# A two-layer decoder trunk: paired memory chunks, an unscaled first softmax, sums and turns in other places, and an end shared by two engines

### Which function is being tuned?

```python
# D=1024, 512 tokens, 256 memory rows; every sub-layer: x <- x + w * rmsnorm(f(rmsnorm(x)))
def rmsnorm(x, g):
    return x * lax.rsqrt(jnp.mean(x * x, axis=-1, keepdims=True) + 1e-6) * g

def mem_xattn(h, m, wq, wkv, wo):           # 4 heads of 128; m = rmsnorm(mem)
    q = h @ wq
    k, v = split(m @ wkv)
    p = softmax(q k^T * 128 ** -0.5)
    return (p v) @ wo

def diff_mixer(q, k, v, lam, ...):          # 4 heads, two softmaxes each
    p = masked_softmax(q k^T * scale + bias)
    a = p[:, 0] - lam_full * p[:, 1]
    return rmsnorm(a v, subln) * (1 - lam_init)

# layer 0: swiglu, NSA + DSA mixer, mem_xattn, swiglu
# layer 1: swiglu, MLA + diff mixer, mem_xattn, swiglu
```

### What does the change do?

1. The memory's eight k and v units go to PSUM in pairs, two units of 256 columns to one bank; one VectorE operation takes a pair out, after chunks 3 to 6 of the seam instead of 0 to 3.
2. In the whole-chunk seams VectorE makes the low part from a second copy of the high part in PSUM, which ScalarE writes. The squares lie in buffers of their own, without a ring, and most post-norm squares in PSUM.
3. The first softmax of each differential pair is not scaled: its sum multiplies the second one's coefficient, and the root of the norm behind it gets the squared sum times 1e-6 in place of 1e-6.
4. In the halved seams the sums and turns stand earlier in TensorE's stream, the second half's root operations are placed by a table, and ScalarE's last copy comes a step after its square.
5. The end (s = 8) is shared: VectorE takes chunks 0, 2, 4, 6, 7, GpSimd 1, 3, 5 (ScalarE applies their gains).
6. The memory norm's sum and turn come one unit later in the output projection.

```diff
-                            if half == 1 and k == 3:
+                            if half == 1 and k == 1:
                                 half_sums(s + 1, 0)
-                            if half == 1 and k == 12:
+                            if half == 1 and k == 8:
                                 turn_half(s + 1, 0)
...
                     for k in range(R):
                         if half == 0:
                             pe.wait_ge(split_done, u0 + k + 1)
-                            pe.wait_ge(chunk_out, c0 + k - R + 1)
+                            pe.wait_ge(chunk_out, c0 - 2 * X_HEADS + 2 * k + 2)
                         for c in range(4 * half, 4 * half + 4):
+                            pe.wait_ge(hi_done, SPLIT[f"pre{s}"] + c + 1)
                             pe.wait_ge(lo_done, SPLIT[f"pre{s}"] + c + 1)
...
                 for k in range(1, KC):
-                    if k == R:
+                    if k == R + 1:
                         key = ("mem", mem)
                         pe.wait_ge(sq_added, ADD[key] + 7)
                         sums(mem_sum, MT, True, True).then_inc(stat_done, 1)
-                    if k == R + 1:
+                    if k == R + 2:
                         turn_r(("mem", mem), MT)
...
                     for k in MEM_SHARES[share]:
-                        u, c = UNIT[f"xkv{mem}"] + k, CHUNK[f"xkv{mem}"] + k
-                        chunk_of_unit(u, c, u % R, c % R, mem_hi, mem_lo, MEM)
+                        u, c = UNIT[f"xkv{mem}"] + k, CHUNK[f"xkv{mem}"] + k // 2
+                        pe.wait_ge(split_done, u + 1)
+                        pe.wait_ge(chunk_out, c - R + 1)
+                        for t in range(KC):
+                            mm = product(c % R, u % R, t, mem_hi[:, t, :], mem_lo[:, t, :], t == 0, t == KC - 1,
+                                         MEM, MEM * (k % 2))
+                        mm.then_inc(unit_done, 1)
...
                 for c in range(KC):
                     act.wait_ge(x_done, X0[s] + c + 1)
+                    if c:
+                        act.wait_ge(lo_done, SPLIT[f"pre{s}"] + c)
                     g = G_PRE + KC * s + c
+                    act.activation(hi_whole, x[:, c, :], ACT.Copy, scale=gains[:, g:g + 1]).then_inc(hi_copied, 1)
                     act.activation(h_hi[:, c, :], x[:, c, :], ACT.Copy, scale=gains[:, g:g + 1]).then_inc(hi_done, 1)
                     square(c)
...
-                dve.wait_ge(hi_done, SPLIT[f"pre{s}"] + c + 1)
-                dve.scalar_tensor_tensor(h_lo[:, c, :], x[:, c, :], gains[:, g:g + 1], h_hi[:, c, :].bitcast(F32),
+                dve.wait_ge(hi_copied, HI0[s] + c + 1)
+                dve.scalar_tensor_tensor(h_lo[:, c, :], x[:, c, :], gains[:, g:g + 1], hi_whole.bitcast(F32),
                                          ALU.mult, ALU.subtract).then_inc(lo_done, 1)
...
-                    if mem is not None and c < R:
-
-                        for k in range(c, c + 1) if c < R - 1 else range(c, 2 * X_HEADS):
-                            leave(f"xkv{mem}", k, k + 1, xkv[:, k, :], r_mem[:])
+                    if mem is not None and 3 <= c < 3 + X_HEADS:
+                        leave_pair(f"xkv{mem}", c - 3)
...
+            def leave_pair(name, p):
+
+                dve.wait_ge(unit_done, UNIT[name] + 2 * p + 2)
+                src = bank[(CHUNK[name] + p) % R][:].rearrange("p (k t) -> p k t", k=2)
+                dve.tensor_tensor(xkv[:, 2 * p:2 * p + 2, :], src, r_mem[:].unsqueeze(1).to_broadcast([P, 2, MEM]),
+                                  ALU.mult).then_inc(chunk_out, 2)
...
-                dve.tensor_tensor(sq_sum[:], sq_sum[:], sq[c % 2][:], ALU.add).then_inc(sq_added, 1)
+                dve.tensor_tensor(sq_sum[:], sq_sum[:], post_square(c), ALU.add).then_inc(sq_added, 1)
...
                 def scale(s):
                     j, info, prob = j0 + s, infos[s], probs_of(phase, s)
+                    if not info["turns"]:
+                        return
                     dve.wait_ge(coef_done, j + 1)
-                    if phase == 2 and info["turns"]:
-                        w = info["w"]
-                        small(dve.tensor_tensor(coef[:, j % 8, 0:1], coef[:, j % 8, 0:1], lam[:, 0:1], ALU.mult))
-                        dve.wait_ge(scaled, j)
-                        dve.scalar_tensor_tensor(prob[:, 0:w], prob[:, 0:w], coef[:, j % 8, 0:1],
-                                                 probs_of(phase, s - 1)[:, 0:w], ALU.mult, ALU.add).then_inc(scaled, 1)
+                    if phase == 2:
+                        w, r = info["w"], coef[:, j % 8, 0:1]
+                        small(dve.scalar_tensor_tensor(r, r, lam[:, 0:1], info["sums"], ALU.mult, ALU.mult))
+                        dve.scalar_tensor_tensor(prob[:, 0:w], prob[:, 0:w], r,
+                                                 probs_of(phase, s - 1)[:, 0:w], ALU.mult, ALU.add).then_inc(scaled, 2)
                         return
...
+            for half, t in enumerate(HALF):
+                for n, c in enumerate(TAIL_POOL):
+                    k = len(TAIL_POOL) * half + n
+                    pool.wait_ge(tail_gained, n + 1)
+                    pool.wait_ge(tail_r, half + 1)
+                    pool.tensor_tensor(y_ffn[:, c, t], y_ffn[:, c, t], r_sb[:, t], ALU.mult).then_inc(tail_mult, 1)
+                    pool.wait_ge(tail_mult, k + 1)
+                    pool.tensor_tensor(x[:, c, t], x[:, c, t], y_ffn[:, c, t], ALU.add).then_inc(tail_x, 1)
```

More of the change, by code:

```diff
@@ L57 @@
 POOL_LAST = 5
+TAIL_POOL, TAIL_DVE = (1, 3, 5), (0, 2, 4, 6, 7)
 N_LOGIT, N_PROB, N_PROBT = 3, 5, 3
@@ L62 @@
 SCALE_AT, TURN_AT, OUT_AT = 3, 4, 6
+SECOND_RSQRT = {(4, 1): 1, (4, 2): 1, (5, 0): 1, (5, 1): 1, (5, 2): 2, (6, 0): 1, (6, 1): 1, (6, 2): 2}
+LAST_RSQRT = {(6, 0): 2, (6, 1): 2, (6, 2): 2, (7, 0): 4}
 DOWN_TILES = (8, 7, 7)
@@ L171, in build @@
     coef = keep.put("coef", [P, 8, 2], F32)
+    diff_sum = keep.put("diff_sum", [P, 4, D_HEADS * NT], F32)
     at_var = keep.at
@@ L275, in build @@
     hi_copy = bank[7][:, HALF[0]].bitcast(F32R)
+    hi_whole = bank[B_STAT][:].bitcast(F32R)
     r_half = (bank[B_RT][:, HALF[0]], bank[B_STAT][:, HALF[1]])
@@ L294, in sq_slot, with pre_square, post_square @@
         return sq_sum[:, HALF[half]] if c == 0 else SQ_SLOTS[(c - 1 + 7 * half) % 8]
[L296 to L302, removed]
+    def pre_square(c):
+        return (sq_sum, *x_bufs[1], *x_bufs[2])[c][:]
+    def post_square(c):
+        return sq_sum[:] if c == 0 else sq[1][:] if c == KC - 1 else bank[B_STEP[c % 2]][:]
     def post_buf(s, c):
@@ L386, in build @@
     ones_set = sem("ones_set")
+    tail_gained = sem("tail_gained")
+    tail_turned = sem("tail_turned")
+    tail_r = sem("tail_r")
+    tail_mult = sem("tail_mult")
+    tail_x = sem("tail_x")
     AUX = {"ev": 48, "mem0": 64, "od": 96, "mem1": 112}
@@ L414, in build @@
     X0 = {s: sum((2 * KC if k in HALVED else KC) for k in range(1, s)) for s in range(9)}
-    HI0 = {s: sum(2 * KC for k in range(1, s) if k in HALVED) for s in range(9)}
+    HI0 = {s: sum((2 * KC if k in HALVED else KC) for k in range(1, s)) for s in range(9)}
     HALF0 = {s: sum((1 if len(HALVED[k]) == 1 else 6) for k in range(1, s) if k in HALVED) for s in range(9)}
@@ L446, in kind_of @@
         s = dict(blocks=i + 1, rows=P, w=w, mask=None, k_lo=None, scale=-DH ** -0.5)
-        s.update(opens=True, closes=True, turns=True)
+        s.update(sums=None, opens=True, closes=True, turns=True)
         if kind == "cmp":
@@ L472, in kind_of @@
                      v=[dv[:, h, j, :] for j in range(i + 1)], parts=[(0, w, od_strip[h % 3][:, off:off + w], None)],
-                     out=(h, slice(0, P), q), turns=e > 0)
+                     out=(h, slice(0, P), q), turns=e > 0, sums=diff_sum[:, 0, NT * h + i:NT * h + i + 1])
         elif kind == "mla":
@@ L623, in _ @@
                 for c in range(0, KC, 2):
-                    sp.wait_ge(x_done, X0[8] + KC * half + c + 2)
+                    sp.wait_ge(x_done, X0[8] + len(TAIL_DVE) * half + sum(k < c + 2 for k in TAIL_DVE))
+                    sp.wait_ge(tail_x, len(TAIL_POOL) * half + sum(k < c + 2 for k in TAIL_POOL))
                     sp.dma_start(a["out"][:, c:c + 2, t], x[:, c:c + 2, t]).then_inc(out_done, 16)
@@ L667, in pre_norm @@
                         pool.wait_ge(pre_added, PRE_ADD[s] + c - 1)
-                    pool.tensor_tensor(sq_sum[:], sq_sum[:], pre_square(s, c), ALU.add).then_inc(pre_added, 1)
+                    pool.tensor_tensor(sq_sum[:], sq_sum[:], pre_square(c), ALU.add).then_inc(pre_added, 1)
             def pre_norm_halves(s):
@@ L855, in turn_half @@
                 mm.then_inc(r_turned, 1)
+                if s == 8:
+                    for i in (2 * half, 2 * half + 1):
+                        mm = pe.transpose(bank[B_SPARE][:, P * i:P * i + P], rs[:, 3, i:i + 1].to_broadcast([P, P]), ident[:])
+                    mm.then_inc(tail_turned, 1)
```

(89 more changed lines are left out.)

### Where does the old version spend its time?

How to read it: one execution, slowest core, us unless ns; L and a number is a source line. 1 busy time by engine, 2 the same in 40 slices (tenths; PEclk the granted TensorE clock), 3 DMA queues, 4 the chain that set the end, 5 groups by cost and what they waited for, 6 DMA issues and landing times.

```text
span 2283.3 us, 32890 instructions
## 1 busy us (share of the span) xinstructions
PE 2213.4 (97%) x11598; PEld 1869.2 (82%) x11598; DVE 1240.8 (54%) x2369; ACT 544.7 (24%) x1322; POOL 1367.9 (60%) x850
## 2 busy tenths in 40 slices
PE   8999999999999999999999999999999999999997
PEld 6888888778888888888898888888778888888886
DVE  6554215798976574552257444135577666654323
ACT  3111003228731531110030000013355145111000
POOL 6666665671448466666667666666432755766662
PEclk9999999999999999999999999999999999999998
DMA  6433332410123223333323333332221312333331
GB/s 238 151 92 100 93 93 74 135 47 20 55 85 102 65 84 92 101 90 94 102 66 110 101 92 94 95 97 89 70 70 45 113 56 65 101 99 94 94 95 52
DMA packets 62419, 206.14 MB, mean 90 GB/s; under 512 B 6832, under 2 KB 9264, under 8 KB 61925
## 3 DMA queue, kind: packets, MB, share of 16 engines
q1 hardware_dynamic: 55168, 187.79, 27.5%
q10 hardware_dynamic: 7140, 16.90, 2.2%
HBM read 201.98 MB, written 8.70 MB: 92 GB/s over the span
## 4 chain that ended last, share of the span: by engine, by line
PE 84%; DVE 11%; issue 2%; ACT 2%; DMA 1%; ACTq 0%; DVEq 0%; POOL 0%; POOLq 0%
PE bank L793 25%; PE bank L795 24%; PE bank L794 24%; PE bank L1073 3%; PE bank L1056 2%; DVE h_lo L1744 1%; PE bank L1040 1%; DVE top L2028 1%; DVE mem_sum L1911 1%; DVE ev_logit L1931 1%; DVE bank L1805 1%; PE bank L1037 1%; PE bank L821 1%; ACT h_hi L1339 1%; PE bank L845 1%
## 5 line engine op out<-in xcount | busy, mean ns | idle before, releaser
L644 POOL TENSOR_TENSOR w_lo<-w_raw,w_hi 128x1024 fp32r<-128x1024 f32 (+1 forms) x358 | 866.3, 2420 | 29.8
L793 PE MATMUL bank<-h_hi,w_hi 128*128 128x512 f32 (+1 forms) x2136 | 801.0, 375 | 12.2 <-DVE h_lo L1819 7.8
L794 PE MATMUL bank<-h_lo,w_hi 128*128 128x512 f32 (+1 forms) x2136 | 793.4, 371 | 0.0
L795 PE MATMUL bank<-h_hi,w_lo 128*128 128x512 f32 (+1 forms) x2136 | 793.4, 371 | 0.0
L642 POOL TENSOR_SCALAR w_hi<-w_raw 128x1024 fp32r<-128x1024 f32 (+1 forms) x358 | 380.0, 1061 | 688.2 <-PE bank L795 519.4
L793 PEld LDWEIGHTS bank<-h_hi,w_hi 128*128 128x128 f32 x2136 | 405.6, 190 | 87.6 <-issue 12.4
L795 PEld LDWEIGHTS bank<-h_hi,w_lo 128*128 128x128 f32 x2136 | 405.2, 190 | 69.4
L794 PEld LDWEIGHTS bank<-h_lo,w_hi 128*128 128x128 f32 x2136 | 405.6, 190 | 66.9
L793 PE MATMUL bank<-act_hi,w_hi 128*128 128x512 f32 (+1 forms) x792 | 290.1, 366 | 0.0
L794 PE MATMUL bank<-act_lo,w_hi 128*128 128x512 f32 (+1 forms) x792 | 289.4, 365 | 0.0
L795 PE MATMUL bank<-act_hi,w_lo 128*128 128x512 f32 (+1 forms) x792 | 289.4, 365 | 0.0
(11 more groups left out here) (283 smaller groups left out, 2410.8 us busy)
## 6 DMA issues: line engine op xcount, KB each, us to landing
w_raw<-in_w_up SPq DMA_DIRECT2D x176, 512.0 KB, 3.6
w_raw<-in_w_down SPq DMA_DIRECT2D x64, 448.0 KB, 3.3
w_raw<-in_w_down SPq DMA_DIRECT2D x32, 512.0 KB, 3.5
w_raw<-in_w_ev_in SPq DMA_DIRECT2D x19, 512.0 KB, 3.6
w_raw<-in_w_xkv SPq DMA_DIRECT2D x16, 512.0 KB, 3.6
w_raw<-in_w_od_in SPq DMA_DIRECT2D x16, 512.0 KB, 3.6
bias_line_rows<-bias_lines ACTq DMA_DIRECT2D x1, 6400.0 KB
ev_strip<-bias_line_rows ACTq DMA_DIRECT2D x16, 256.0 KB, 2.9
```

Source lines behind the costliest of these rows:

```text
L644: pool.tensor_tensor(w_lo[j][:, 0:cols], raw[j][:, 0:cols], w_hi[j][:, 0:cols].bitcast(F32), ALU.subtract).then_inc(split_done, 1)
L793: pe.matmul(out, w_hi[j][:, w], hi, start=first, stop=False)
L794: pe.matmul(out, w_hi[j][:, w], lo, start=False, stop=False)
L795: return pe.matmul(out, w_lo[j][:, w], hi, start=False, stop=last)
```

### What were the times without the change?

| | |
|---|---|
| median of 3 runs | 2281.11 us (2280.79 to 2283.26) |
| profiled execution | 2285.34 us, span 2283.3 us |
| TensorE matmul busy | 2213.4 us (97%) |
| VectorE busy | 1240.8 us (54%) |
| GpSimd busy | 1367.9 us (60%) |
| ScalarE busy | 544.7 us (24%) |
| chain that ended last | TensorE 84%, VectorE 11%, issue 2%, ScalarE 2%, DMA 1% |

### What did the forecast say?

The prediction took TensorE to bound the kernel, through its waits and the stretch after its last product. Terms of 11, 3, 2.5, 4 and 1.5 us sum to 22 us, giving 2259 us, range 2250 to 2269 us.

### Did it help?

New time over old: 0.9875, so faster.

| | before | after |
|---|---|---|
| median | 2282.19 us (2280.79 to 2284.85, 4 runs) | 2254.57 us (2253.34 to 2255.72, 4 runs) |
| profiled execution | 2285.34 us, span 2283.3 us | 2254.80 us, span 2253.0 us |
| ratio | | 0.9875, 95% interval 0.9861 to 0.9889 |

The kernel is 27.6 us faster; 22 us were forecast, with a range of 2250 to 2269 us. So far the total. The parts came out otherwise than the terms of the sum.

What follows compares the result with a forecast made beforehand.

Steps and rivals of the forecast that it cites:

- the two seams from a mixer to the memory attention: Mixer to memory attention: low parts near 746 ns instead of 2061 and paired memory units gain 5 to 6 us each, 11 us.
- the five seams at an FFN: Halved seams: earlier turns, fewer small VectorE operations and the later copy take a third to a half of 7.8 us, 3 us.
- the differential softmax: Unscaled first softmax: sixteen scalings leave VectorE and most of TensorE's 3.6 us wait on differential probabilities goes, 2.5 us.
- the end: Kernel end: five VectorE chunks instead of eight save about 3 us, the second root's 3.8 us wait shrinks about 1; 4 us.
- the rest: Cheaper square sums and the later memory norm may together give 1.5 us.
- The reason given for the waits of 9.2 us: Mixer-to-memory-attention seams: pairs need no bank twice, so memory units no longer wait; TensorE had waited 9.2 us for k and v.
- GpSimd's sums as a danger: Slower case: GpSimd's sums of squares end whole-chunk seams later and TensorE waits for the root in halved seams; 2288 us, chance 0.02.
- the memory norm: Memory norm placed later: with cheaper square sums it may give 1.5 us.

### Why was the prediction right in its total and wrong in its terms?

The forecast of 2259 us for the measured 2254.6 us rested on a sum of 22 us: 11 for the two seams from a mixer to the memory attention, 3 for the five seams at an FFN, 2.5 for the differential softmax, 4 for the end, 1.5 for the rest. The largest term was too large, and the 3 us for the seams at an FFN were nearly five times too small. That the total came near the measured 27.6 us is in part luck: about 12 us too little there stand against about 9 us too much in the largest term, the softmax and the end.

**The main cause of the measured gain is the five seams at an FFN.** With all of their new order undone (places of sums and turns, the table of small root operations, the later copy) and the rest of the change kept, the kernel took 2270.1 us, 14.8 us more by the ratios to the kernel before. The prediction took a third to a half of one row, 7.8 us of TensorE's waits for low parts. The step that failed is the size of this term, in two ways. Nearly the whole row went (0.9 us are left), and with it two rows that were not counted, 2.6 us for ScalarE's squares (0.6 left) and 1.3 us for high parts (0.5 left): 9.7 us of listed waits. And a wait costs more than the list says: from one pre norm's sums to the next these stages are 14.7 us longer with the new order undone, 10.3 us of it idle and 4.4 us busy time of TensorE. In each of the three stages with a granted clock of 1.00 TensorE is busy 0.9 us longer. Rows account for it: in the stream the products begin 0.12 us apart, but the last one before a wait runs out its 0.28 us and the one after the first behind it begins 0.19 us later, by estimate 0.23 us for each of the four waits of a stage. Another 1.5 us of busy time lie in the seam behind the first memory attention (s = 3), where the clock was lower with the order undone (0.80 for 0.86 over 25 us), for which no run shows the reason.

The mechanism is one of dates, not of work. TensorE's products behind a seam need VectorE's low parts; VectorE needs the root, which waits until TensorE comes to two small turns in its own stream. With only TensorE's places put back the kernel lost 10.0 us of the 14.8. With only the second half's turn put back, three products later, TensorE waited 1.06 us for the next low part and four of five seams became 1.1 us longer; that kernel took 2262.5 us, 7.5 us more by the ratio, of which about half lies outside the seams, at a stretch where its granted clock was lower. In the three seams that stood at a clock of 1.00 in all these kernels the new order is worth 3.2 us each: 1.1 us the second half's turn, 0.8 us the other places, and 1.3 us the table and the copy.

**The two seams with the memory units: right in the mechanism, but part of the term was given back.** VectorE's low part with its second operand in PSUM took 747 instead of 2061 ns, and each seam became 5.9 us shorter, as forecast. The Trainium skill, "SBUF — State Buffer", section "Who interferes with whom", says that a VectorE instruction with two SBUF inputs contends with a GpSimd instruction that reads SBUF, and one with at most one SBUF input, outside the two-port modes, does not. The trace agrees: GpSimd is busy for 37 of 40 us in this stretch before and after, and the same operation costs 1314 ns less with one input in PSUM. But with the low parts and the memory units of both seams put back the kernel lost 6.4 us by the ratio, 8.8 us by the stages concerned, not 11. The step that failed is taking what the seam gains for what the kernel gains. In the first softmax behind each seam 1.6 us come back, and the seam after one of them ran at a lower granted clock with the change (0.86 for 0.93 over 25 us), 1.5 us, for which no run shows the reason. TensorE's waits for scaled probabilities there rose from 0.9 to 2.2 us. GpSimd, which goes from its sums of squares to splits of the output weights, ends these splits 13.8 us after the seam's last mark, 11.4 us before the change; so an early scaling of the probabilities now falls on the last split. The timeline after shows it:

```profile
738.52 2.34 POOL L655 TENSOR_TENSOR w_lo<-w_raw,w_hi 128x1024 fp32r<-128x1024 f32 x1
...
739.03 1.99 DVE L2018 TENSOR_SCALAR x_prob<-x_prob,coef 128x256 f32<-128x256 f32 x1
...
741.08 0.44 PE L1081 MATMUL bank<-ident,x_prob 128*128 128x128 f32 x2 [1.56 <-DVE x_prob L2018]
```

The scaling takes 1.99 us, over five times one that is undisturbed (0.35 us), and ends 0.16 us after GpSimd's split; TensorE waits 1.56 us for it. The same section of the Trainium skill says that a tensor_scalar in a two-port mode and a GpSimd operation exclude each other for a whole instruction, so that the later one is blocked; these three rows fit that. That another date of the split would bring the 1.6 us back is argued and not shown, as no run moved it.

**The reason given for the waits of 9.2 us was wrong.** The prediction held that the pairs end them, since no bank is needed twice. With single banks and fast low parts the kernel took 2254.3 us, the same as with pairs, and 1.3 us of waits were left; with pairs and slow low parts it took 2262.3 us, as much as with neither (2262.7 us). The pairs do take that row out of the list, but with slow low parts the wait only moves: TensorE then stands 6.5 us before the first query products, up to 2.6 us at a time, until a pair has left. The low parts alone made VectorE late; beside fast low parts the pairs give nothing.

**GpSimd's sums as a danger: half true.** The forecast named as the way to a slower kernel that GpSimd's sums of squares end these seams and that TensorE waits for the root in the halved ones. They do end them now (TensorE waits 1.3 us for them, and the chain runs through GpSimd's splits and sums for 23 us of each), but earlier than the low parts did before. Waits for the root did not come in the halved seams; the only one left is at the end of the kernel.

**The differential softmax was over-sized, the memory norm under-sized.** VectorE's work in the 90 us of this softmax fell from 54.1 to 47.7 us, but TensorE's wait for the combined probabilities only from 3.6 to 3.3 us, and near its end (1661.83 us before, 1641.37 us after) the odd mixer is 0.7 us ahead, where 2.5 were forecast. The step that failed is that a wait named after an engine shrinks with that engine's load; here, by the program, it ends a chain of exponential, reciprocal, coefficient and combination that has as many links as before. From the last attention outputs to the post-norm sums, where the memory norm was moved, the even mixer gained 1.3 and the odd one 1.2 us, and the waits of 2.1 us for that norm's root are gone: 2.5 us for the 1.5 forecast with the cheaper sums. No run put either back alone, so these shares are read from the stages.

**The end was over-sized: 1.2 us from the last sums of the pre norm on instead of 4.** The forecast counted VectorE's work, eight chunks against five, and left out GpSimd's time for its own three and the store behind them. The wait for the second root did shrink by about 1 us (3.8 to 2.5 us). From the end of the last post-norm sums to the end of the span it was 14.0 us and is 12.5 us. VectorE's five chunks are done 1.1 us before GpSimd's three: GpSimd begins later, because ScalarE first copies the root out of PSUM, and takes 0.72 us for each of two operations a chunk. The timeline of the end, after:

```profile
2247.72 0.42 DVE L1863 TENSOR_TENSOR x_res<-x_res,bank 128x256 f32<-128x256 f32 x1
...
2248.50 0.72 POOL L805 TENSOR_TENSOR x_res<-x_res,y_ffn 128x256 f32<-128x256 f32 x1
```

The span ends 3.8 us after GpSimd's last sum; before, it ended 2.6 us after VectorE's. By the program the store of chunks 4 and 5 now waits for GpSimd and the store of 6 and 7 stands behind it in one queue; that this makes the 1.2 us between 2.6 and 3.8 is argued and not shown, as no run changed it.

### What carries over to other kernels?

Look first at when an engine that is the bottleneck does the small work that others wait for: moving a turn of two small matmuls by three products was worth 1.1 us in each of the four seams whose clock stayed the same, and no operation became cheaper by it. A wait's row names the engine that came last, not what made it late: before redesigning the handed-over buffers, make the slow operation in that engine's loop fast and see whether the wait is still there. When a seam gets shorter, ask what another engine with a list of its own will be doing at the new date.

### What did the runs show of the hardware?

The granted clock falls in the two seams behind the memory attention, in every kernel profiled: 0.86 or 0.93 over the 25 us about such a seam (0.80 in two cases), so part of the stretch is at 1.2 instead of 2.4 GHz. Just before, TensorE does 20 matmuls of one column for a half's sums; a product of 256 columns then takes 0.41 instead of 0.28 us. Whether these matmuls are the cause no run tests. The waits that the change took away did not end this. The number of low stretches differs from kernel to kernel without a cause that these runs show: s = 3 stood at 0.86 after the change and at 0.93 with its low parts undone, and was 1.5 us shorter there, though that seam is the same in both. In the kernel with only TensorE's places put back the two memory attentions had 0.94 for 1.00 over 30 us and were 1.6 and 1.5 us longer. At the start of the first attention the profiles of three of the eight kernels, the one before among them, show a clock of 0.53 to 0.69 over 11 us, the others 1.00, with 3.0 to 3.9 us between them. Differences of two stages below some 2 us are read only where the clock is the same.
